# Two sums per token instead of four, with each accumulating scatter behind the landing of the former

## The diff under test

One tensor of sums takes the place of two, so that each token has two sums. GpSimd waits, ahead of each scatter but the first, until the scatter of the block just before has landed; that wait takes the place of two others. Half as many rows are zeroed. The last stage holds all nine tiles of two sums, TensorE adds the low 512 columns from two operands instead of four, and GpSimd alone adds the high ones, so that an addition on VectorE goes.

```diff
@@ attention stage, zeroing
-                for k in range(*((2 * i, 2 * i + 2) if i < 2 else (i + 2, i + 3))):
-                    rows = dram["y"][k % 2].rearrange("(p t) n -> p t n", p=P)[:, 4 * (k // 2):4 * (k // 2) + 4, :]
+                if 4 * i < 2 * SUM_ROWS // P:
+                    rows = dram["y"].rearrange("(p t) n -> p t n", p=P)[:, 4 * i:4 * i + 4, :]
                     sp.dma_start(rows, zero[:].unsqueeze(1).to_broadcast([P, 4, D])).then_inc(sums_zero, 16)
-            sp.wait_ge(sums_zero, 160)
+            sp.wait_ge(sums_zero, 80)
@@ expert stage, GpSimd
                     gather(k, b + 4)
-                    if not first(i):
-
-                        pool.wait_ge(y_out[k], i * 16)
-                        pool.sem_inc(passed, 1)
-                    if not (first(i) and k < 2):
-
-                        pool.wait_ge(y_out[(k + 2) % 4], (i + k // 2) * 16)
+                    if not (first(i) and k == 0):
+
+                        pool.wait_ge(y_out[(k + 3) % 4], (i + (k > 0)) * 16)
                         pool.sem_inc(passed, 1)
                     pool.tensor_copy(si[k][:], keep["tab"][:, b, 1:2]).then_inc(si_done, 1)
...
-                    pool.indirect_dma_start(out=dram["y"][k % 2], out_offset=bass.IndirectOffsetOnAxis(ap=si[k][:], axis=0),
+                    pool.indirect_dma_start(out=dram["y"], out_offset=bass.IndirectOffsetOnAxis(ap=si[k][:], axis=0),
@@ last stage
-        NS = 4
-        NB = 6
+        NS = 2
+        NB = NT
...
                 for i in range(NS):
-                    at = SUM_ROWS * (i // 2) + t * P
-                    sp.dma_start(sums[:, t % NB, i, :], dram["y"][i % 2][at:at + P, :]).then_inc(sum_in[t % NB], 16)
+                    at = SUM_ROWS * i + t * P
+                    sp.dma_start(sums[:, t, i, :], dram["y"][at:at + P, :]).then_inc(sum_in[t], 16)
...
-                pool.tensor_tensor(s[:, 0:2, :], s[:, 0:2, :], s[:, 2:4, :], ALU.add).then_inc(high_done, 1)
+                pool.tensor_tensor(s[:, 0, :], s[:, 0, :], s[:, 1, :], ALU.add).then_inc(high_done, 1)
...
+                dve.wait_ge(low_done, t + 1)
+                dve.tensor_tensor(r[t % 2][:, 0:H], ps_r[t % 2][:], g2[:, 0:H], ALU.mult).then_inc(low_read, 1)
                 dve.wait_ge(high_done, t + 1)
-                dve.tensor_tensor(r[t % 2][:, H:D], s[:, 0, :], s[:, 1, :], ALU.add).then_inc(g_done, 1)
-                dve.wait_ge(low_done, t + 1)
-                dve.tensor_tensor(r[t % 2][:, 0:H], ps_r[t % 2][:], g2[:, 0:H], ALU.mult)
-                dve.wait_ge(g_done, 2 * t + 1)
-                dve.tensor_tensor(r[t % 2][:, H:D], r[t % 2][:, H:D], g2[:, H:D], ALU.mult).then_inc(g_done, 1)
-                dve.wait_ge(g_done, 2 * t + 2)
+                dve.tensor_tensor(r[t % 2][:, H:D], sums[:, t, 0, H:D], g2[:, H:D], ALU.mult).then_inc(g_done, 1)
+                dve.wait_ge(g_done, t + 1)
                 dve.tensor_tensor(keep["x1"][:, t, :], keep["x1"][:, t, :], r[t % 2][:], ALU.add).then_inc(x_done, 1)
```

More of the change, by code:

```diff
@@ L2055, in combine @@
             sem("low7_done"), sem("high7_done"), sem("g7_done"), sem("x7_done"), sem("ssq7_done"), sem("std7_done"), sem("rstd7_done"), sem("out7_done"))
+        low_read = sem("low7_read")
         stored = [sem(f"stored{i}") for i in range(2)]
@@ L2061, in _ @@
             for t in range(NT):
-                if t >= NB:
-                    sp.wait_ge(low_done, t - NB + 1)
-                    sp.wait_ge(g_done, 2 * (t - NB + 1))
                 for i in range(NS):
-                    at = SUM_ROWS * (i // 2) + t * P
-                    sp.dma_start(sums[:, t % NB, i, :], dram["y"][i % 2][at:at + P, :]).then_inc(sum_in[t % NB], 16)
+                    at = SUM_ROWS * i + t * P
+                    sp.dma_start(sums[:, t, i, :], dram["y"][at:at + P, :]).then_inc(sum_in[t], 16)
                 if t == 1:
@@ L2073, in _ @@
             for t in range(NT):
-                pe.wait_ge(sum_in[t % NB], 16 * NS * (t // NB + 1))
+                pe.wait_ge(sum_in[t], 16 * NS)
                 if t >= 2:
-                    pe.wait_ge(g_done, 2 * (t - 1))
+                    pe.wait_ge(low_read, t - 1)
                 for i in range(NS):
-                    last = pe.matmul(ps_r[t % 2][:], keep["ident"][:], sums[:, t % NB, i, 0:H], start=(i == 0), stop=(i == NS - 1))
+                    last = pe.matmul(ps_r[t % 2][:], keep["ident"][:], sums[:, t, i, 0:H], start=(i == 0), stop=(i == NS - 1))
                 last.then_inc(low_done, 1)
@@ L2083, in _ @@
             for t in range(NT):
-                s = sums[:, t % NB, :, H:D]
-                pool.wait_ge(sum_in[t % NB], 16 * NS * (t // NB + 1))
-                pool.tensor_tensor(s[:, 0:2, :], s[:, 0:2, :], s[:, 2:4, :], ALU.add).then_inc(high_done, 1)
+                s = sums[:, t, :, H:D]
+                pool.wait_ge(sum_in[t], 16 * NS)
+                pool.tensor_tensor(s[:, 0, :], s[:, 0, :], s[:, 1, :], ALU.add).then_inc(high_done, 1)
         @block.vector
@@ L2151, in program @@
         dram["h2"] = nc.dram_tensor("h2_rows", (T, D), F32, kind="Internal").ap()
-        dram["y"] = [nc.dram_tensor(f"sum_rows{i}", (2 * SUM_ROWS, D), F32, kind="Internal").ap() for i in range(2)]
+        dram["y"] = nc.dram_tensor("sum_rows", (2 * SUM_ROWS, D), F32, kind="Internal").ap()
         def stage(build):
```

## The program it belongs to

```python
def moe(x, router_w, router_bias, wg, wu, wd, swg, swu, swd):
    ...
    gates = jnp.sum((idx[..., None] == jnp.arange(N_EXPERTS)).astype(jnp.float32) * w[..., None], axis=-2)
    h = jax.nn.silu(jnp.einsum('td,edf->tef', xt, wg)) * jnp.einsum('td,edf->tef', xt, wu)
    routed = jnp.einsum('tef,efd->td', h * gates[..., None].astype(h.dtype), wd)
    ...
xl = xl + g2 * moe(modulate(rms_norm(xl, norm_ffn_g[l]), sh2, sc2), *moe_p)
...
y_sample = rms_norm(xl, final_norm_g)
```

## Where the time went without the edit

| | |
|---|---|
| median of three runs | 1784.59 us |
| profiled execution | 1785.4 us, span 1783.6 us |
| TensorE busy | 1547.1 us, 87% |
| VectorE, ScalarE, GpSimd busy | 776.8, 503.0, 588.7 us |
| scatter, line 1863 | 2184 ns on average on GpSimd |
| waits of line 1836 for a landing of a scatter | 26 from `mix` and 11 from `y`, at most 0.9 us |
| 1200 to 1400 us | TensorE busy 194.42 of 200 us, DMA share 1.04, 338 GB/s |
| 1600 to 1700 us | TensorE busy 86.71 of 100 us, DMA share 0.55, 103 GB/s |
| last stage | reads issued from 1710.84 us, span ends at 1783.6 us |

### Its profile

One profiled execution on the slowest core, in us unless ns is written; L12 is line 12 of the kernel. 1 busy time (PEld: TensorE's weight loads), 2 busy tenths in 40 slices (PEclk: granted clock), 3 DMA queues, 4 the chain that ended last, 5 costly groups with the idle time before them and its releaser, 6 DMA issues. The chain is left out here.

```text
span 1783.6 us, 28574 instructions
## 1 busy us (share of the span) xinstructions
PE 1547.1 (87%) x9111; PEld 918.0 (51%) x9112; DVE 776.8 (44%) x1497; ACT 503.0 (28%) x1141; POOL 588.7 (33%) x612
## 2 busy tenths in 40 slices
PE   5999999656663899999989869999989999999745
PEld 2654445445452687845555535555545555555411
DVE  2300000266746555528877324444434444444329
ACT  2300000143324455211110003433333343333312
POOL 0000000176650521011112643555545555555422
PEclk8999999856576899999999989999999999999968
DMA  8220000000002981410200029999999999996467
GB/s 318 77 94 0 24 0 3 14 1 7 1 1 67 414 348 47 167 68 30 100 25 1 0 96 300 333 339 330 341 341 342 332 330 296 277 263 138 74 247 307
DMA packets 93495, 289.50 MB, mean 162 GB/s; under 512 B 12190, under 2 KB 15602, under 8 KB 93170
## 3 DMA queue, kind: packets, MB, share of 16 engines
q1 hardware_dynamic: 66210, 199.96, 29.2%
q0 software_dynamic: 25920, 83.91, 19.6%
q10 hardware_dynamic: 1296, 4.72, 0.7%
HBM read 222.09 MB, written 76.94 MB: 168 GB/s over the span
## 5 line engine op out<-in xcount | busy, mean ns | idle before, releaser
L1914 PE MATMUL ps_g<-w_exp,mix 128*64 x1408 | 326.3, 385 | 5.6 <-DVE own_gu L2009 2.8
L1917 PE MATMUL ps_g<-own_gu,mix 128*64 128x256 f32 x1408 | 326.4, 385 | 0.0
L1914 PEld LDWEIGHTS ps_g<-w_exp,mix 128*64 128x64 f32 x1408 | 187.2, 138 | 107.6 <-issue 10.8
L230 PE MATMUL psP<-wring,hT 128*128 128x512 f32 (+1 forms) x576 | 216.7, 539 | 0.0
L1863 POOL DMA_INDIRECT sum_rows<-mix,scatter_row x66 | 144.1, 2184 | 172.1 <-DVE mix L1952 146.2
L1917 PEld LDWEIGHTS ps_g<-own_gu,mix 128*64 128x64 f32 x1408 | 187.2, 138 | 0.0
L1886 PE MATMUL ps_y<-w_exp,hidT 128*64 x352 | 171.6, 610 | 6.2 <-ACT own_d L1965 6.2
L1887 PE MATMUL ps_y<-own_d,hidT 128*64 128x512 f32 x352 | 171.6, 610 | 0.0
L230 PEld LDWEIGHTS psP<-wring,hT 128*128 128x128 f32 x576 | 109.4, 190 | 107.6 <-issue 103.9
L2009 DVE COPY own_gu<-w_exp 128x2048 f32 x89 | 109.3, 1228 | 57.1 <-issue 42.2
L1288 PE MATMUL ps_o<-wo,mixT 128*128 128x512 f32 x288 | 125.2, 592 | 0.5 <-DVE h L1541 0.5
(11 more groups left out here) (313 smaller groups left out, 2564.3 us busy)
## 6 DMA issues: line engine op xcount, KB each, us to landing
w_exp<-in_exp_w_gate SPq DMA_DIRECT2D x64, 512.0 KB
w_exp<-in_exp_w_up SPq DMA_DIRECT2D x64, 512.0 KB
w_exp<-in_exp_w_down SPq DMA_DIRECT2D x64, 512.0 KB
sum_rows<-zero_row SPq DMA_DIRECT2D x10, 2048.0 KB
sums<-sum_rows SPq DMA_DIRECT2D x36, 512.0 KB
ada_ring<-in_w_ada SPq DMA_DIRECT2D x8, 2048.0 KB
wring<-in_w_ada SPq DMA_DIRECT2D x4, 2048.0 KB
wring<-in_w_in SPq DMA_DIRECT2D x4, 2048.0 KB
```

Of the source, the lines that this page charges most:

```text
L230: last = pe.matmul(bank, hT[:, j, t * P:(t + 1) * P], w[:, j, 0:what[1]], start=(j == 0), stop=(j == KD - 1))
L1914: pe.matmul(ps_g[par][0:HALF, 0:2 * FF].rearrange("p (k f) -> p k f", k=2), xT[par][:, j * P:j * P + HALF], w[:, bass.ds(slot * 3, 2), ff] ...
L1917: last = pe.matmul(ps_g[par][HALF:P, 0:2 * FF].rearrange("p (k f) -> p k f", k=2), xT[par][:, j * P + HALF:(j + 1) * P], own_gu[par][:, :, ...
```

## Expected

The prediction took TensorE to bound the expert stage before, and the chain of scatter landings after the change. 1785 + 200 for the expert stage - 22 for the last stage gave about 1960 us, between 1870 and 2050 us.

## Measured

Change in run time: +7.6%.

The changed kernel takes 1920.2 us (1917.49 to 1921.15, four runs) against 1785.43 us, the median of four runs of the kernel before. The ratio is 1.0757, with a 95% interval of 1.074 to 1.0774, so it is about 135 us slower. The profiled execution has a span of 1919.4 us.

A forecast was written before the change was run, and what follows sets the result against it.

The forecast's parts named there:

- The main cause: Expert stage: each scatter needs the landing of the block just before, which takes longer than a block; +200 us.
- The landing: Expert stage: time from a scatter's start until it has landed, estimated at 8 to 8.5 us on average, period 9.4 us.
- The step before: Expert stage of the kernel before: one block about every 6.8 us, from two scatters 6.81 us apart.
- The last stage: Final stage of 72.8 us: one 0.68 us operation goes, a multiply shortens; 2.5 us a tile, about 22 us gained.
- The halved zeroing: Zeroing of half as many rows, in a stage with idle DMA: worth nothing.
- four output buffers: Expert stage: the four buffers only delay the onset of the loss; no size given.
- The other side: Expert stage: every scatter lands in about 6 us, period 7.2 us, 32 us lost, last stage regains more; 1780 us.

## Looking back

### Why the prediction was right in direction and too high in size

**What held.** The forecast was 1960 us, between 1870 and 2050, slower. The measured time is 1920.2 us. The main cause is the one named: each accumulating scatter waits for the landing of the scatter of the block just before, and from the start of a scatter to its landing it takes longer, with the restart, than TensorE needs for a block. With this wait put alone into the kernel before, which keeps its two tensors and four sums, the time goes from 1785.12 to 1938.09 us, +153.0 us. The scatters then follow each other every 8.79 us instead of 7.01, and each of 87 is held by the landing of the one before.

The Trainium skill, "DMA: Bandwidth & Descriptors", in "Rules for kernel authors", says that nothing holds the bytes between the read and the write of an accumulating DMA, so that another write that lands in between is lost. By that rule the wait cannot be dropped once neighbours add to the same rows; no run here shows such a loss.

**The landing was mis-sized.** The prediction estimated the landing at 8 to 8.5 us on average, from one of 9.3 to 10.1 us in the kernel before, and a step of 9.4 us. The landing measured 7.4 us on average (median 6.8) and the step 8.80 us: the 0.18 us copy and the 0.92 us behind it leave about 7.7 us of an average step from a start to the release. The estimate took too little off for what the wait changes: with it only one scatter is in flight, and the weights come at a slower pace (274 GB/s on the DMA engines from 1200 to 1400 us, against 338 before). In the kernel after, the median landing was 7.3 us from 1200 to 1500 us, with weights on the engines, and 6.3 us behind 1730 us, when the last had arrived. In the kernel before, by the semaphore events of its trace, it was 9.7 us from 1200 to 1500 us, over the 39 of 43 scatters with all their events on record, and single landings behind 1600 us, without weights, took 6.6 to 7.3 us. So most of what made the earlier landing long goes with the stretch in which weights arrive; how the fall from 9.7 to 7.3 us splits between the slower weights and the single scatter in flight was not measured.

The row from which the 9.3 to 10.1 us were read names the landing of a scatter as what released a gather. That is not a wait of the program, and neither are the others of its kind: a gather waits only for TensorE's transposes and for GpSimd's copy of its row numbers, and the same 0.85 us stand before gathers that no landing is named for. The time holds all the same, as the last event of that scatter came 9.6 us after its start.

**The step before was mis-sized too.** The prediction set the old step at 6.81 us, from two neighbouring scatters, and multiplied 2.5 us by 80 blocks to 200 us. From first to last scatter the old step is 7.01 us, there are 87 steps, and 1.79 times 87 is 156 us. The landing set too long and the old step set too short both made the loss too large; the seven steps left out took a little off it.

**The last stage.** It was expected to give back 22 us. It gave 19.5 us by the spans of the stage, 72.8 to 53.3, and alone in the kernel before it brought 1785.12 to 1767.44 us, 17.7 us. One 0.68 us addition went from VectorE, and the multiply that had taken 2.53 us beside a 2.35 us add of GpSimd took 0.68 to 1.16 us. But the shorter add of GpSimd still overlapped VectorE's other operations: two of the nine final scalings took 2.11 us and one 2.38, against 1.28 undisturbed. The two parts measured alone, +153.0 and -17.7, give 1920.4 us. The halved zeroing was worth nothing, as forecast, but not because the DMA engines were idle: their share from 600 to 640 us was 1.04 before and 0.83 after, and the expert stage began 0.1 us earlier.

**How the wait reaches TensorE.** The prediction said that four output buffers only delay the onset, which reads as if TensorE would stop for want of a buffer. The trace shows it stopping for input: 124.0 us in 50 waits for gathered rows, against one of 14.6 us before, since GpSimd issues the gather of four blocks ahead only after the scatter that had to wait. It is the chain and not TensorE that sets the pace: in 74 of the 88 scatters the last thing waited for was GpSimd's own copy of the row numbers, with TensorE's output already there. TensorE's busy time grew too, from 1547.1 to 1568.1 us, with the granted clock, as a mean share of full speed, from 0.98 to 0.93 between 1200 and 1400 us, in which it was busy for 166.88 us instead of 194.42. That is a consequence: with the same wait and scatters that write instead of adding, the clock there is 0.98 and the time 1791.88 us, and from 1800 to 1835 us in the changed kernel, at a clock of 1.00, the scatters still follow each other every 7.6 us, each held by the landing before it.

**The other side.** The forecast's strongest objection was that every scatter might land as quickly as the lone last one, about 6 us, for a step of 7.2 us and no loss in sum. Behind the last weights the step was mostly 7.4 to 8.0 us, which is near it, but most of the stage runs beside the weights.

### What to carry to other kernels

When accumulating DMAs into the same rows are put in a chain, compare the time from one start to the next, landing and restart included, with the time of a block, and not the time that the issuing engine is busy: here 8.8 us against 7.0, while each issue took 1.6 us. Two tensors that take turns kept two transfers in flight here and hid a landing of 9.7 us behind two blocks of 6.8 us; the price was a last stage over four sums instead of two, 17.7 us, and it saved 153.0 us. Size the landing under the load that the change leaves: here the one read beside faster weights and a second scatter, 9.6 us, was 2 us longer than the average in the chain.

### What the runs showed of the hardware that was not expected

Halving the bytes does not halve the landing. With half the columns in each of the 128 rows its mean fell from 7.4 to 6.3 us, and GpSimd's part of a scatter stayed at 1605 ns. The last scatter of each of the two kernels, which has no gather behind it and no weights beside it, landed after 6.3 us with whole rows and after 4.7 us with half rows.

The addition in memory costs more. The last scatter of the changed kernel started at 1854.05 us; in the kernel whose scatters write and do not add it was this one:

```profile
1725.67 1.04 POOL L1859 DMA_INDIRECT sum_rows<-y,scatter_row  x1 [8.00 <-DVE y L1948]
```

The rates of the DMA engines around the two, in slices of 0.5 us, first the adding one from 1850 us, then the writing one from 1722 us:

```profile
GB/s 188 205 221 50 9 0 0 0 0 0 0 0 131 82 25 147 229 205 180 49 0 0 0 0 0 0 0 0 0 0 0 0 0 0 139 262 279 311 418 418
GB/s 0 0 0 0 0 0 0 0 0 0 197 410 418 25 0 0 0 0 0 0 0 0 0 0 0 0 0 0 0 0 0 164 270 336 336 418 377 279 320 377
```

In the first line the rates ahead of the first gap belong to earlier transfers, and in both those at the end to the reads of the last stage. With the addition the 0.52 MB move in at most 4 us, from about 2 to 6 us after the start; written plainly they move in at most 2 us, from 1.3 to 3.3 us after it. By the semaphore events the first landed after 6.3 us and the second after 3.4 us. As the adding scatters with a gather behind them also landed after 6.3 us in the median there, that gather adds little where no weights come in; beside the weights its share was not tried. GpSimd's part of a scatter fell to 1038 ns in the median.

The Trainium skill, "DMA: Bandwidth & Descriptors", in "Anatomy of one DMA — SWDGE (gpsimd) path", gives about 2.0 us and the bytes at 436 GB/s; for 128 rows of 4 KB an estimate by that page is 3.2 us. The lone plain write, at 3.4 us, is near it; the adding scatter, at 6.0 us even at its fastest, is not, and the measurement decides.
